# Other banks for the memory queries, another order of the first output rows, and the last gate ahead of the last group norm

### What does this kernel compute?

```python
for i in range(2):                       # layer 0: retention, layer 1: convolution
    h = rmsnorm(x, norm_pre_g[i])
    if i == 0:
        branch, xq, gate = retention_branch(h @ ret_w_in[0], positions)   # rotary q, k; group norm per head
        w_out = ret_w_out[0]
    else:
        branch, xq, gate = conv_branch(h @ conv_w_in[0], ...)             # glu, depthwise conv, layer norm, silu
        w_out = conv_w_out[0]
    xa = memory_attention(xq, mem_k, mem_v)                               # 4 heads over 256 memory rows
    y = concatenate([branch, xa], -1) * silu(gate)                        # 1536 + 512 columns
    x = x + rmsnorm(y @ w_out, norm_post_g[i])
```

### What does the change do?

The memory queries of layer 0 go to banks 4 to 7 in place of 0 to 3, and the transposes, keys and values of the memory, which are made behind them in the first stage of a sequence, go to banks 0 to 3 in place of 4 to 7. In layer 1 the attention blocks of chunks 0, 1 and 2 are each done by a call of their own ahead of the transposes of rows 2 and 3; before, chunks 0 and 1 shared a call and chunk 2 came behind those transposes. On ScalarE the last gate of a retention stage (`m` 15) is evicted ahead of the last half of the last chunk's group norm.

```diff
                 def mem_queries0(g):
                     w = ("in0", g, 7)
                     for j in range(4):
-                        fill(("xq", 0, g, j), j)
-                        project(bank(j), w, lambda k: wk(w, k)[:, j * 128:(j + 1) * 128], lambda k: hT[:, k, :],
-                                j == 0, j == 3).then_inc(s_full[j], 1)
+                        b = 4 + j
+                        fill(("xq", 0, g, j), b)
+                        project(bank(b), w, lambda k: wk(w, k)[:, j * 128:(j + 1) * 128], lambda k: hT[:, k, :],
+                                j == 0, j == 3).then_inc(s_full[b], 1)
 
                 def mem_keys_values(s):
                     for mc in range(2):
                         t.wait_ge(s_hb, N.at("hb", ("mem", s, mc)))
-                        fill(("tr", "mem", s, mc), 4 + mc)
-                        transposes(4 + mc, hb[mc], 8).then_inc(s_full[4 + mc], 1)
+                        fill(("tr", "mem", s, mc), mc)
+                        transposes(mc, hb[mc], 8).then_inc(s_full[mc], 1)
...
-                        b = 6 + h % 2
+                        b = 2 + h % 2
...
-                        b = 4 + mc
+                        b = mc
...
                     t.wait_ge(s_wo1[0], 64 * (g + 1))
-                    out_rows(g, (0, 1), (12, 13, 14, 15))
+                    for c in range(3):
+                        out_rows(g, (c,), (12, 13, 14, 15))
                     if nx:
                         norm_transposes(*nx, 2)
                         norm_transposes(*nx, 3)
-                    out_rows(g, (2,), (12, 13, 14, 15))
                     out_rows(g, (3,), (12, 13, 14, 15))
...
                         if c < 3:
                             head(g, c + 1)
-                        group_norm(g, c, 1)
+                        if c < 3:
+                            group_norm(g, c, 1)
                         gate(0, g, 4 * c + 3)
+                        if c == 3:
+                            group_norm(g, c, 1)
```

### What does the profiler show before the change?

The page is one execution under the profiler, slowest core; times in us unless marked ns, Lnnn a source line. Parts: engine busy times, 40 slices in busy tenths (PEclk is TensorE's granted clock), DMA queues, the critical chain, the costliest instruction groups (busy, mean ns, idle before and its releaser), DMA issues.

```text
span 2631.0 us, 46463 instructions; the slowest of 8 cores (2595.9 to 2631.0 us)
## 1 busy us (share of the span) xinstructions
PE 2298.6 (87%) x14656; PEld 1102.3 (42%) x14656; DVE 1247.9 (47%) x2939; ACT 1182.8 (45%) x2417; POOL 340.2 (13%) x337
## 2 busy tenths in 40 slices
PE   2667658699899999999999899899899989899998
PEld 1224225344444544444444444544444444544443
DVE  2425236334427666534426556542525756642625
ACT  2036017245362735546362453636355452635444
POOL 2701141000003022100002113100000313100000
PEclk9779779899999999999999999999999999999999
DMA  9999599685775334376675333447584533437583
GB/s 168 172 149 159 124 156 173 131 195 175 185 187 188 105 108 134 105 171 198 183 188 189 112 129 112 145 106 195 167 201 148 177 129 103 155 92 181 171 195 112
DMA packets 258698, 405.96 MB, mean 154 GB/s; under 512 B 35424, under 2 KB 139888, under 8 KB 256288
## 3 DMA queue, kind: packets, MB, share of 16 engines
q1 hardware_dynamic: 217584, 368.10, 49.5%
q0 software_dynamic: 40880, 34.88, 10.7%
HBM read 407.41 MB, written 64.75 MB: 179 GB/s over the span
## 4 chain that ended last, share of the span: by engine, by line
PE 61%; DVE 8%; another core or an unknown queue 6%; issue 6%; DMA 6%; ACT 5%; SPq 3%; POOL 3%; DVEq 0%; ACTq 0%; POOLq 0%
PE psum L395 32%; PE psum L568 9%; PE psum L588 7%; PE psum L621 6%; PE psum L404 2%; SPq L1490 2%; DMA win_s<-ret_w_in 2%; DMA arena<-wout_s 2%; DMA arena<-glu_s 2%; DVE small L903 1%; POOL small L1392 1%; DVE state L924 1%; PE psum L630 1%; PE psum L492 1%
## 5 line engine op out<-in xcount | busy, mean ns | idle before, releaser
L395 PE MATMUL psum<-hT,WS 128*128 128x512 bf16 x4096 | 937.3, 382 | 14.0 <-DMA WS<-win_s 8.0
L395 PEld LDWEIGHTS psum<-hT,WS 128*128 128x128 bf16 x4096 | 397.5, 98 | 474.6 <-issue 36.3
L395 PE MATMUL psum<-WS,hT 128*128 128x512 bf16 x1792 | 420.3, 391 | 80.7 <-DMA WS<-win_s 55.6
L1392 POOL TENSOR_TENSOR small<-small,mhalf 128x4 f32<-128x4 f32 (+1 forms) x148 | 117.9, 798 | 2167.8 <-DVE small L797 1533.7
L395 PEld LDWEIGHTS psum<-WS,hT 128*128 128x128 bf16 x1792 | 176.2, 100 | 299.8 <-issue 114.9
L568 PE MATMUL psum<-arena,yT 128*128 128x512 bf16 x1024 | 244.9, 400 | 47.9 <-DMA arena<-wout_s 45.4
L588 PE MATMUL psum<-arena,yT 128*128 128x512 bf16 x1024 | 226.2, 382 | 12.1 <-ACT yT L1208 12.1
L975 DVE SCALAR_TENSOR_TENSOR glu<-arena,psum 128x512 bf16<-128x512 f32 x96 | 65.8, 686 | 304.8 <-ACT arena L1298 304.8
L1124 ACT ACTIVATE junk<-psum 128x1024 bf16<-128x1024 f32 x64 | 65.4, 1021 | 314.2 <-PE psum L568 200.6
L621 PE MATMUL psum<-arena,WD 128*32 128x512 bf16 x3072 | 187.2, 386 | 12.0 <-DMA arena<-glu_s 12.0
L1182 ACT ACTIVATE xqT<-psum 128x512 bf16<-128x512 f32 x64 | 38.2, 597 | 312.4 <-PE psum L395 312.4
(11 more groups left out here) (103 smaller groups left out, 2588.3 us busy)
## 6 DMA issues: line engine op xcount, KB each, us to landing
WS<-win_s SPq DMA_DIRECT2D x736, 256.0 KB, 5.9
arena<-glu_s SPq DMA_DIRECT2D x384, 135.0 KB, 4.3
arena<-wout_s SPq DMA_DIRECT2D x48, 512.0 KB, 7.5
X<-x SPq DMA_DIRECT2D x32, 512.0 KB, 9.4
out<-X SPq DMA_DIRECT2D x32, 512.0 KB, 3.2
arena<-wout_s SPq DMA_DIRECT2D x16, 896.0 KB, 6.6
win_s<-ret_w_in POOLq DMA_DIRECT2D x12, 1024.0 KB, 83.2
glu_s<-glu SPq DMA_DIRECT2D x72, 128.5 KB, 4.0
```

What stands on the lines that cost most here:

```text
L395: ins = t.matmul(out, lhsT=lhs(k), rhs=rhs(k), start=(k == 0), stop=(k == 7))
L1392: p.tensor_tensor(out=x, in0=x, in1=mhalf[:, 0:n], op=ALU.pow).then_inc(s_rstd, 1)
```

### How fast was the old version?

| | |
|---|---|
| time of the profiled execution | 2632.59 us |
| its span, slowest core | 2631.0 us (cores 2595.9 to 2631.0) |
| TensorE matmuls busy | 2298.6 us, 87% |
| VectorE busy | 1247.9 us, 47% |
| ScalarE busy | 1182.8 us, 45% |
| TensorE waiting for input weights (`WS<-win_s`) | 63.6 us, 28 times |
| TensorE waiting for output weights (line 568) | 45.4 us, 4 times, all in the first 1000 us |
| transposes waiting for normed rows (`hb`) | 38.5 us, 15 times, longest 22.6 |
| projections waiting for the rotation (line 826) | 30.8 us, 3 times, longest 25.2 |
| transposes waiting for a gate (`yT`, line 1208) | 15.1 us, 8 times |
| output rows of layer 1 waiting for a gate | 12.1 us, 8 times |

### Faster or slower?

The kernel needs nearly the same time, 0.36% more.

The kernel became slower: 2639.26 us median against 2635.11 us for the kernel before (20 runs of each), ratio 1.0036 with a 95% interval of 1.0023 to 1.0048. That is about 9.5 us more, where 18 us less had been forecast. The profiled execution took 2646.04 us, with a span of 2644.5 us on the slowest core (2605.0 to 2644.5). TensorE is busy 2305.6 us where it was busy 2298.6 us, with the same 14656 matmuls; the mean granted clock of its cores is 0.952 to 0.959, before 0.959 to 0.967.

A forecast was written before the change was run, and what follows sets the result against it. TensorE, 87% busy, was taken as the bound, so only its waits could be won: 13.8, 5 and 1.4 us, about 20 us, less a few returned as load waits, giving 2614 us (2605 to 2628); faster 0.80.

The forecast's parts named there:

- the order of the output rows: End of a convolution stage: chunk 2's eight attention matmuls run before the transposes, filling TensorE's waits; 13.8 us over 8 stages.
- eight matmuls fewer are left: Convolution stage end: the second transpose still starts at 1240.98, with less work behind it; 1.73 us in each stage.
- The early gate: End of a retention stage: the gate fits into ScalarE's idle 1.85 us; 0.8 us in six stages, 5 us.
- the time from the last gating product to the output matmuls: Retention stage end: gating products end at 1085.9 at the earliest, output matmuls can begin near 1086.1.
- The new banks for the memory queries: Second sequence's first stage: the 4.2 us wait goes but nothing is gained there; elsewhere 1.4 us once.
- The forecast's rival: TensorE meets missing weight and copy loads, later norm transposes hold VectorE's layer norm: 2638 us; no separate chance given.

### Why was the prediction wrong?

The main cause of the outcome is the order of the output rows at the end of the convolution stages. Alone it slowed the kernel by 0.58% (0.35 to 0.80%), where 13.8 us (0.5%) had been promised for it, and it did so in two ways. Both are seen in the stage end, the time from the last gate's matmul to the last output row's of a convolution stage, a mean over eight cores and the seven stages that have transposes at their end.

The forecast said that the transposes of rows 2 and 3 start when ScalarE has their normed rows, so that with chunk 2's eight matmuls moved ahead of them the same end has less to do. The step that failed is its sentence that behind the second transpose "eight matmuls fewer are left: 1.73 us in each of 8 stages". The count of matmuls was right, and so was the reading that the transposes start at a time that ScalarE sets. What was left out is what those eight matmuls, chunk 2's, had done in their old place: they covered the time in which VectorE reads the transposes out of PSUM banks 2 and 3, which chunk 3's rows use next. Without them chunk 3's rows wait 1.48 us in the stage shown, 10.8 us in the seven stages that have transposes. So most of the gain of 1.73 us was given back on the spot. With chunk 3's rows placed behind eight blocks of the other chunks this wait is gone, the stage end takes 32.81 us in place of the changed kernel's 35.91 and the 34.28 of before, 1.47 us less than before, and the kernel took 0.9957 (0.9920 to 0.9993) of the time before. The eighth stage, the last, has no transposes, and there the gain came: its wait for the last gate of 2.4 us became one of 0.7 us, the 1.7 us of the forecast, and its end went from 30.86 to 28.50 us.

The second way isn't in the prediction at all: TensorE's clock. The sum was made at one speed. Moving the matmuls ahead put the pauses side by side: 1.02, 1.14 and 1.48 us with sixteen small transposes between them. Behind them the granted clock is 0.5, the level of 1.2 GHz, in all 56 stage ends (8 cores, 7 stages), for 5.73 us on average, before in 20 of 56 and for 1.28 us. Those microseconds fall on the densest matmuls of the stage: the output rows were busy 238.7 us in place of 226.2, with no matmul more. Nor is it one execution's chance: the mean granted clock of the cores was 0.963 before (22 executions) and 0.955 after (18). Filling the two waits for normed rows with useless matmuls, with the bank wait left as it was, took the stage end from 35.91 to 34.31 us and the clock back to what it was before. So the clock costs about 1.6 us a stage and the bank wait about 1.5 us more (34.31 to 32.81, the stage end without that wait).

Seven stage ends longer by 1.63 us are 11.4 us, the last one shorter by 2.4 us leaves 9.0 us, and the measured ratio is worth 9.5 us. That this comes so near is in part luck: the sum is a mean over the cores and the ratio goes by the slowest, and in the traced executions the mean span of the eight cores rose by 5.9 us (2614.7 to 2620.6). With the new rows order alone the same sum gives 5.8 us and the ratio 15; with chunk 3's rows later it gives 12.7 us less and the ratio 11.3 less.

The early gate at the end of the retention stages was forecast at 0.8 us a stage in six stages, 5 us. The mechanism was right, and the size was too high: the wait for the gate (15.1 us) went, a wait of 12.8 us for the memory gating on VectorE came, and 2.3 us are left. The mis-sized term is the time from the last gating product to the output matmuls: the forecast allowed 0.2 us, and in the stage shown it is 0.57 us (the products end at 1712.06, the matmuls begin at 1712.63). The stages' time shows no gain: a mean of 147.00 us before and 146.97 us after, from the fifth stage on and without the second sequence's first.

The new banks for the memory queries were forecast at nothing but 1.4 us. That was right: 5.1 us less of waits for the rotation, 6.1 us more for VectorE's memory rows behind it. With these two edits alone, the rows order put back, the kernel took 1.0014 (0.9991 to 1.0037) of the time before: no gain that can be measured.

The forecast's rival ended at 2638 us, next to the measured 2639.26, but by luck. In it weight and copy loads come too late, which gives everything back, and the transposes run later and hold VectorE's layer norm. The transposes aren't later (7.26 us behind the ones before them in both kernels). TensorE's waits for input weights, output weights and convolution copies rose by 5.5, 6.3 and 2.6 us on the profiled core, but that rise lies in the first 1000 us; over the eight cores the mean of the three together rose by 2.2 us only (116.3 to 118.5), and with the same edits and chunk 3's rows later the kernel kept a gain of 0.43% (0.07 to 0.80%).

### What carries over to other kernels?

Work that stands between a producer and the reuse of its buffer is cover, even if nothing says so: before moving it, ask which bank or buffer the next instruction needs, and who still reads it. Count TensorE's pauses by where they lie and not by their sum alone: waits of 1 to 3 us that were apart, and are bunched around a few small matmuls, can cost the clock of the dense work behind them: here a stage end grew by 1.1 us with waits that add up to 0.2 us more (3.9 us against 3.7). Where a wait can't be removed, put matmuls of the same stage into it that need neither the late operand nor the busy bank.

### What did the runs show that was not expected?

With chunk 2's rows back behind the transposes, and only chunks 0 and 1 in calls of their own, the sum of the waits was nearly as before (3.9 us against 3.7) and the first of them lay behind sixteen matmuls; the clock was low in 55 of 56 stage ends in place of 20, and the stage end took 35.38 us in place of 34.28.

The clock also falls more often at the start of the convolution stages, where no edit acts: 14 times in 48 stages before (the fifth stage on, 8 cores), 35 times in the changed kernel, and 23 to 33 times in the five other kernels, though the waits in the stages shown are the same. Before, with the clock at 1.00 from 1746.60 to 1770.00:

```profile
1752.35 0.38 PE L473 MATMUL psum<-memkT,xqT 128*128 128x256 bf16 x2 [1.68 <-ACT arena L1199]
1753.26 0.38 PE L473 MATMUL psum<-memkT,xqT 128*128 128x256 bf16 x2 [0.53 <-ACT arena L1199]
```

and after, at 0.93 from 1756.50 to 1780.00:

```profile
1762.26 0.38 PE L474 MATMUL psum<-memkT,xqT 128*128 128x256 bf16 x2 [1.69 <-ACT arena L1200]
1763.17 0.42 PE L474 MATMUL psum<-memkT,xqT 128*128 128x256 bf16 x2 [0.53 <-ACT arena L1200]
```

So these waits alone don't decide whether the clock falls. What does was not tried; in each edited kernel's one trace the count was higher.
